# Who makes the low halves: GpSimd or VectorE, in the first stage of an eight-core decoder layer

### Which function is being tuned?

```python
mod = silu(c) @ w_ada + b_ada                  # 2048 x 6144
shift, scale, gate = split(mod, 3)
h = rms_norm(x, pre_norm) * (1 + scale) + shift
proj = h @ w_in
...                                             # three head groups over proj
y = concat([y_conv, y_fox, y_nsa]) @ w_out
x = x + gate * rms_norm(y, post_norm)
```

### Which lines change?

GpSimd's whole loop of low halves goes. VectorE makes them between its conditioning units at fixed places: in step k, after the first conditioning unit, `h_lo(k-1)`; after the second, the low half of step k-1's key piece; after the third, the sum of step k-2's key piece (it was after the second); after the fourth, the low half of `first(k)`. In the tail the low half of the next piece stands ahead of the sum of this one, and those of the second stage's first two split units come behind all tail pieces.

```diff
-FLUSH_AT = 1
+H_AT, EARLY_LO_AT, FLUSH_AT = 0, 1, 2
...
         def lo_of(w):
-            return (pool_lo, POOL_W.index(w) + 1) if w in POOL_W else (lo_done, DVE_W.index(w) + 1)
+            return lo_done, S_OF[w] + 1
...
+            def h_low(k):
+
+                dve.wait_ge(h_full, k + 1)
+                dve.tensor_tensor(h_lo[:, k, :], x_mix[:, k % 2, :], h_hi[:, k, :].bitcast(F32),
+                                  ALU.subtract).then_inc(h_ready, 1)
+
             for k in range(KT):
...
+                    if q == H_AT and k >= 1:
+                        h_low(k - 1)
+                    if q == EARLY_LO_AT and k >= 1:
+                        for w in STEP_W[k - 1][1:]:
+                            lo_half(w)
                     if q == FLUSH_AT and k >= 2:
                         early_sums(k - 2)
+                lo_half(STEP_W[k][0])
...
             early_sums(KT - 2)
+            h_low(KT - 1)
+            for w in STEP_W[KT - 1][1:] + TAIL_W[:1]:
+                lo_half(w)
...
-            behind = max(0, N_TAIL - NSPLIT)
+            behind = TAIL_W[1:] + ISSUE[N_FIRST - 1]
             for n, e in enumerate(range(NE - N_TAIL, NE)):
                 ada_before(WEIGHTS[EARLY_AT[min(e + 2, NE - 1)]])
+                for w in behind[n:n + 1]:
+                    ada_before(WEIGHTS[w] - NRAW + 1)
+                    lo_half(w)
                 early_sum(e)
-                if n >= behind:
-                    for w in ISSUE[N_FIRST - 1][n - behind:n - behind + 1]:
-                        ada_before(WEIGHTS[w] - NRAW + 1)
-                        lo_half(w)
+            for w in behind[N_TAIL:]:
+                ada_before(WEIGHTS[w] - NRAW + 1)
+                lo_half(w)
...
-            def lo_half(w):
-                hi, lo = split(w)
-                pool.wait_ge(hi_done, S_OF[w] + 1)
-                pool.tensor_tensor(lo, raw(w), hi.bitcast(F32), ALU.subtract).then_inc(pool_lo, 1)
-
-            for k in range(KT):
-                lo_half(STEP_W[k][0])
-                pool.wait_ge(h_full, k + 1)
-                pool.tensor_tensor(h_lo[:, k, :], x_mix[:, k % 2, :], h_hi[:, k, :].bitcast(F32),
-                                   ALU.subtract).then_inc(h_ready, 1)
-                for w in STEP_W[k][1:]:
-                    lo_half(w)
-            for w in TAIL_W:
-                lo_half(w)
```

More of the change, by code:

```diff
@@ L239 @@
 KF_END = {i: last_of("tile", lambda a, i=i: a[1] == i) for i in range(KF_EARLY, HF)}
-POOL_W = list(range(N_FIRST))
 def is_split(kind, where):
@@ L250 @@
 S_OF = {w: s for s, w in enumerate(SPLIT_W)}
-DVE_W = [w for w in SPLIT_W if w not in POOL_W]
 ISSUE = {w: [] for w in range(N_FIRST - 1, NW)}
@@ L481, in layer_program @@
             sem(n) for n in ("y_ready", "mix_read", "y_gained", "y_scale", "fin_done"))
-        pool_lo, h_ready, turned = (sem(n) for n in ("pool_lo", "h_ready", "turned"))
+        h_ready, turned = (sem(n) for n in ("h_ready", "turned"))
         block = ctx.enter_context(nc.Block())
         def lo_of(w):
-            return (pool_lo, POOL_W.index(w) + 1) if w in POOL_W else (lo_done, DVE_W.index(w) + 1)
+            return lo_done, S_OF[w] + 1
         def split(w):
@@ L1231, in _ @@
             early_sums(KT - 1)
-            behind = max(0, N_TAIL - NSPLIT)
+            behind = TAIL_W[1:] + ISSUE[N_FIRST - 1]
             for n, e in enumerate(range(NE - N_TAIL, NE)):
                 ada_before(WEIGHTS[EARLY_AT[min(e + 2, NE - 1)]])
+                for w in behind[n:n + 1]:
+                    ada_before(WEIGHTS[w] - NRAW + 1)
+                    lo_half(w)
                 early_sum(e)
-                if n >= behind:
-                    for w in ISSUE[N_FIRST - 1][n - behind:n - behind + 1]:
-                        ada_before(WEIGHTS[w] - NRAW + 1)
-                        lo_half(w)
-            assert len(ISSUE[N_FIRST - 1]) <= N_TAIL - behind
+            for w in behind[N_TAIL:]:
+                ada_before(WEIGHTS[w] - NRAW + 1)
+                lo_half(w)
             dve.wait_ge(own_hi, KT)
```

### Where does the old version spend its time?

How to read it: one execution, slowest core, us unless ns; L and a number is a source line. 1 busy time by engine, 2 the same in 40 slices (tenths; PEclk the granted TensorE clock), 3 DMA queues, 4 the chain that set the end, 5 groups by cost and what they waited for, 6 DMA issues and landing times.

```text
span 506.7 us, 6082 instructions; the slowest of 8 cores (497.2 to 506.7 us)
## 1 busy us (share of the span) xinstructions
PE 464.4 (92%) x2296; PEld 309.8 (61%) x2296; DVE 302.2 (60%) x478; ACT 163.2 (32%) x269; POOL 115.1 (23%) x55
## 2 busy tenths in 40 slices
PE   0866998999998999799999999989999999999995
PEld 0454786877776887466555666666555575765341
DVE  1889999898799847112333378996746644221112
ACT  3661435443433341002111325553122221132112
POOL 0046687764797860000000000000000000000000
PEclk9989899999999999989999999999999999999998
DMA  8999999999999967999999999999999999997893
GB/s 216 323 331 334 302 271 336 284 305 274 305 311 312 310 203 183 292 341 321 314 341 337 302 289 324 333 324 327 312 304 331 339 313 306 342 316 235 238 358 109
DMA packets 47175, 151.33 MB, mean 299 GB/s; under 512 B 5493, under 2 KB 6533, under 8 KB 46636
## 3 DMA queue, kind: packets, MB, share of 16 engines
q1 hardware_dynamic: 46924, 150.68, 93.7%
q10 hardware_dynamic: 192, 0.27, 0.1%
q0 software_dynamic: 32, 0.01, 0.0%
HBM read 150.39 MB, written 0.55 MB: 298 GB/s over the span
## 4 chain that ended last, share of the span: by engine, by line
PE 60%; DMA 14%; DVE 11%; issue 6%; POOL 3%; SPq 3%; ACT 2%; DVEq 0%; ACTq 0%
DMA w_raw<-stream 13%; PE bank L731 11%; PE bank L596 11%; PE bank L597 9%; PE bank L598 9%; DVE w_raw L1176 8%; PE bank L752 6%; PE bank L742 2%; DVE w_lo L1122 2%; POOL w_lo L1442 2%; DMA rel<-rel_bias 2%; PE bank L641 1%; PE bank L607 1%; SPq L571 1%; POOL h_lo L1447 1%
## 5 line engine op out<-in xcount | busy, mean ns | idle before, releaser
L935 ACT ACTIVATE w_hi<-w_raw 128x512 fp32r<-128x512 f32 (+6 forms) x92 | 73.2, 798 | 175.5 <-DMA w_raw<-stream 161.6
L1122 DVE TENSOR_TENSOR w_lo<-w_raw,w_hi 128x512 fp32r<-128x512 f32 (+2 forms) x58 | 49.3, 857 | 80.5 <-ACT w_hi L935 80.1
L1442 POOL TENSOR_TENSOR w_lo<-w_raw,w_hi 128x896 fp32r<-128x896 f32 (+7 forms) x34 | 84.0, 2476 | 37.1 <-ACT w_hi L935 37.1
L596 PE MATMUL bank<-w_hi,h_hi 128*128 128x512 f32 (+1 forms) x192 | 73.0, 380 | 1.9 <-DVE w_lo L1122 1.9
L597 PE MATMUL bank<-w_lo,h_hi 128*128 128x512 f32 (+1 forms) x192 | 68.8, 359 | 0.0
L598 PE MATMUL bank<-w_hi,h_lo 128*128 128x512 f32 (+1 forms) x192 | 68.7, 358 | 0.0
L731 PE MATMUL bank<-w_raw,xo_mix 128*64 128x512 f32 (+2 forms) x288 | 66.2, 561 | 1.1 <-DMA w_raw<-stream 1.1
L596 PEld LDWEIGHTS bank<-w_hi,h_hi 128*128 128x128 f32 x192 | 36.4, 190 | 27.8 <-issue 18.8
L596 PE MATMUL bank<-h_hi,w_hi 128*128 128x512 f32 x112 | 44.6, 398 | 3.8 <-POOL w_lo L1442 2.0
L598 PE MATMUL bank<-h_hi,w_lo 128*128 128x512 f32 x112 | 43.7, 390 | 0.0
L597 PE MATMUL bank<-h_lo,w_hi 128*128 128x512 f32 x112 | 43.7, 390 | 0.0
(11 more groups left out here) (203 smaller groups left out, 600.2 us busy)
## 6 DMA issues: line engine op xcount, KB each, us to landing
w_raw<-stream SPq DMA_DIRECT2D x224, 512.0 KB, 9.6
w_raw<-stream SPq DMA_DIRECT2D x34, 256.0 KB, 9.7
w_raw<-stream SPq DMA_DIRECT2D x18, 448.0 KB, 10.1
x_sb<-x SPq DMA_DIRECT2D x4, 1024.0 KB, 12.2
w_raw<-stream SPq DMA_DIRECT2D x7, 384.0 KB, 6.0
w_raw<-stream SPq DMA_DIRECT2D x8, 274.0 KB, 8.3
w_raw<-stream SPq DMA_DIRECT2D x8, 262.0 KB, 8.5
bias_t<-t_rows SPq DMA_DIRECT2D x6, 128.0 KB, 6.5
```

Of the source, the lines that this page charges most:

```text
L596: pe.matmul(dst, a_hi, b_hi, start=first, stop=False)
L935: act.activation(split(w)[0], raw(w), ACT.Copy).then_inc(hi_done, 1)
L1122: dve.tensor_tensor(lo, raw(w), hi.bitcast(F32), ALU.subtract).then_inc(lo_done, 1)
L1442: pool.tensor_tensor(lo, raw(w), hi.bitcast(F32), ALU.subtract).then_inc(pool_lo, 1)
```

### What were the times without the change?

| | |
|---|---|
| three runs | 508.15, 508.28, 510.34 us; median 508.28 us |
| profiled execution | 509.0 us, of which 506.7 us are the span of its slowest core (core 3) |
| spans of the eight cores | 497.2 to 506.7 us |
| granted TensorE clock | 0.986 to 0.991 of full speed |

### What did the forecast say?

Three near-limits in the first stage: TensorE, VectorE and the stream, whose ring waits for TensorE. Stream 4.3 plus lag 1.6 minus tail 0.4 makes 5.5 us, 508.3 to 502.8 us; 8 in 10: 498 to 509.

### Faster or slower?

The edit saved 0.64% of the run time.

The changed kernel takes 506.08 us as the median of 9 runs, beside 508.28 us for the kernel before in 9 runs. The ratio of the two is 0.9936 with a 95% interval of 0.992 to 0.9952, which is 3.2 us less. The forecast was 5.5 us less, a ratio of 0.989. The profiled execution took 506.41 us for a span of 504.6 (core 2), where the one before took 509.0 for 506.7.

The account below looks back on a forecast made before the run.

Parts of the forecast that it names:

- VectorE's load: First-stage step: collisions with GpSimd go, low halves come; VectorE 8.8 to 8.1 us a step, under TensorE's 9.0.
- third rival: VectorE's stretching is not GpSimd's doing, units keep 2.05 us in the first stage; 527 us, chance 0.03.
- The head start: Steps 0 to 3: `first(2)` at 47.7 and `first(3)` at 57.7, 3.9 us earlier; feeds the stream's term, not added.
- The stream: Steps 4 to 15: TensorE frees the ring earlier, rate rises from 299 to 310.5 GB/s; gain 4.3 us, bounds 0 and 8.2.
- first rival: Stream stays at 299 GB/s, bound by memory and not the ring; gain 1.2 us, 507.1 us, chance 0.18.
- The waits of the new order: First-stage waits behind `h_full` or `hi_done` on VectorE, priced at nothing; without cover each up to 1 us a step.
- lag at `first(15)`: Landing of `first(15)` to its start on TensorE: 6.1 to 4.5 us, 1.6 gained, bounds 0 and 2.5.
- "slower" rival: TensorE waits one unit more for the sum in each of 12 steps, 14.9 us; 512 us, chance 0.11.
- likeliest case: The forecast itself: 5.5 us gained, median 502.8 us, 500 to 507 with terms at their ends; chance 0.51.
- The tail: Behind `first(15)`: low halves 0.3, 0.2 and 0.6 us late, mostly hidden by the stream wait; cost 0.4, 0 to 1.3.
- GpSimd's own time: GpSimd's own 115 us go and nobody else needed them; second stage untouched, TensorE 234.0 of 240 us, stream 322 GB/s.
- rule of the Trainium skill: Where VectorE is saturated, offloading may make sense, but between VectorE and GpSimd might not help; first half points to 527 us.

Follow-up runs that it names:

- pair of runs with dummy work: Changed kernel plus unused GpSimd work at its old places: subtractions of two SBUF tiles, ratio 1.1002 to the kernel before; memset of 128x1536, ratio 0.9927.
- two-pass run: Changed kernel with the sum behind the second conditioning unit and first-stage key pieces without their `hi` by `h_lo` product; ratio 0.9754 to the kernel before.
- three places: Changed kernel with the sum of step k-2's piece behind the second, third (as changed) or fourth conditioning unit: 0.9855, 0.9936, 1.0027 to the kernel before.
- chip B: One of the chips used; on it ran the memset run (0.9927), GpSimd subtractions beside VectorE (1.1002) and the sum behind the second unit (0.9856).
- tail's order: Changed kernel with the tail's low halves ahead of the conditioning units there; no ratio, median 514.48 us, profiled execution 502.01 us.
- memset: Changed kernel with GpSimd filling 128x1536 of a buffer nobody reads at its old places; ratio 0.9927 to the kernel before.

### Why the forecast came out as it did

It had the direction, and the time lies in its range; its size was 5.5 us, the measured one 3.2. By its own parts:

1. **VectorE's load: right.** Units of 1.34 and 1.28 us for the forecast's 1.27 to 1.34, low halves as priced, and in the stretch of 116.3 us VectorE is busy 96.9 us (104.5 before on core 3, 102.9 on core 2; forecast under 100). That GpSimd's subtractions are the cause, not the first stage itself, is shown by the pair of runs with dummy work. So the third rival (527 us) is out.
2. **The head start: right.** Forecast 47.7 and 57.7, measured 46.6 and 56.6 on core 2; over 8 cores 4.2 us at `first(3)`, forecast 3.9.
3. **The stream: the term came out too large, 1.6 us for 4.3.** Core 2 has the 311 GB/s of the forecast, but it had 309 before, so that this figure was met by chance. The working took core 3's 299 for the kernel's, and the mean of the cores went from 306 to 310. The unit of `first(15)` is taken up 1.6 us earlier in the mean. The direction was right: the two-pass run shows that the stream wasn't bound by memory at 299, as the first rival had it, as it goes to 329 with a lighter TensorE. What kept it down is in 4.
4. **The waits of the new order: the step that failed.** The forecast had the sum's new place as a term of the lag at `first(15)` alone, 6.1 to 4.5 us, 1.6 gained, and waits at nothing elsewhere. The lag itself came near: 6.1 to 5.0 in the mean of the cores, 1.1 gained. (Its working takes 3.0 us for two units at 310 GB/s; by its own figures that is 3.2 to 3.4, and the lag 4.1 to 4.3.) On core 2 the unit landed at 168.49 and TensorE started at 174.00, 5.5 behind:

```profile
168.49 0.95 ACT L933 ACTIVATE w_hi<-w_raw 128x896 fp32r<-128x896 f32 x1 [5.61 <-DMA w_raw<-stream]
```

   The miss is what the same place costs ahead of step 15, where it also holds back the stream that waits for TensorE. The three places show it: 0.9855, 0.9936, 1.0027, 4.1 us from the second to the third, and on chip B 1.6 of the 2.5 us at `first(15)` are its unit's later arrival. It is met above all in step 4, 13.9 us in the changed kernel's profile for 10.3 before. The head start lets TensorE come 3 to 4 us earlier to a VectorE that has no free time there, and two results are late. The own norm's 1.8 us ahead of `h_lo(4)`, which the forecast's queue didn't have, make the first of them late, but they aren't the cause of the lost time: without them the ratio is the same with the sum third (0.994) and with the sum second (0.9862), and with the sum third a second wait for a sum came in step 5.
   A part of the loss is the clock. In the two other profiles with sum third and norm early (tail's order, memset) the clock fell in step 4 on 7 cores, and the step took 13.1 us there on average, and stayed at 2.4 GHz on 9, which took 12.0. In the changed kernel's own profile it fell on all 8. There it fell longest on three (0.77 over step 4, which took 14.6 to 14.8 us) and less on five (0.87 to 0.88, 13.1 to 13.9 us). So of the 3.6 us lost in that profile between 1 and 2 are the clock's and the rest is waits: an estimate, from the 1.1 us between the two groups of cores and the 1.9 between 12.0 and 13.9, and across chips. Why it fell on all 8 cores there and on 7 of 16 in the others stays open.
   The "slower" rival named this mechanism, TensorE waiting for a sum one unit further back, and put its price at a unit in each of 12 steps, 14.9 us. Met was 4.1 us by the ratios, and in the means of chip B two thirds of the delay are in one step: in most steps VectorE had the sum ready before TensorE came. The mechanism was given a chance as a case of its own, when it belonged into the sum of the likeliest case with a size. With the sum in its old place the gain is 7.3 us, not 5.5. That kernel has the shorter lag too (0.9 us on chip B), so the rest of the sum was short by about 1 us, if at all.
5. **The tail: sizes wrong, cover right.** The waits are 1.00 us at the second tail piece (on five of the eight cores), 0.60 at a later one and 0.96 at the first panel unit (on all), where 0.3, 0.2 and 0.6 were forecast. TensorE comes to the first panel unit 21.8 us behind `first(15)`, 19.1 before, and at the end of the span at most 1.0 of these 2.7 us is left, inside the forecast's 0 to 1.3. The ratios show nothing: 0.9866 with the tail's order changed and 0.9862 without.
6. **GpSimd's own time: right,** it cost nobody anything to take away, and the second stage is as it was, 322 GB/s and 234.7 us of TensorE in 240.

On the rule of the Trainium skill weighed ahead of the run (Perfetto Trace Analysis, Optimizing Scalar/DVE Operations): VectorE was in use for 104.5 of 116.3 us and yet took back work from GpSimd with profit, so its second half, that moving work between these two might not help, is the one that the runs bear out. One moved instruction a step (`h_lo`) is worth nothing either way.

The best version run is the changed kernel with the sum behind the second unit, where it was before: 0.9855 of the time before, 7.3 us, in two runs of their own.

### What carries over to other kernels?

When work moves into a fixed order on one engine, price each result by the moment at which its reader comes for it, step by step, above all in the step where a head start brings the reader earliest; a place in the order can cost more than half of what the change brings (4.1 of 7.3 us here). Busy time doesn't show it: VectorE was less busy after the change, and one constant still moved the kernel by 4 us. Before work goes to GpSimd, see whether both engines read SBUF with it: then an instruction moved can lengthen one of VectorE's by more than it saves (1.28 to 3.11 us here, for a low half of 1.09). And where a rate differs from core to core, set a core beside itself or the mean beside the mean: 2.6 of the 4.3 us of the stream's term are the difference between 299 GB/s on one core and 306 in the mean.

### What did the runs show of the chip that was not expected?

- A short stall costs more than its length. On core 2 two waits of 1.47 and 1.92 us, less than 4 us apart, were followed by matmuls 0.42 us apart for a few us (clock 0.72 over 72 to 78), where two of 0.49 and 0.65 us left the clock at 2.4 GHz. In the memset run, with the same order, the fall came on 3 of 8 cores only, and a core with waits of 2.04 and 1.93 us kept 2.4 GHz, so such stalls make it possible and not certain.
- GpSimd's memset of 128x1536, 1.38 us each and 50 of them, did nothing to VectorE's two-input units (1279 ns beside 1278), while with subtractions of 128x896 and 128x512 in the same places the second unit of a step took 2873 ns and `h_lo` 1857 ns, from 1280 and 687. The wider of these subtractions took 2643 ns themselves, where GpSimd's shortest before is 2.18 us and VectorE does the same in 1.09.
- The effect is far from linear. One such subtraction a step (512 columns) costs nothing; three a step with VectorE's new work besides put `first(15)` 50 us back, as VectorE then has no free time at all.
